# The expert dot products of a 1,024-token encoder block, each cut into two instructions

**Profiler page.** The page is one execution under the profiler, slowest core; times in us unless marked ns, Lnnn a source line. Parts: engine busy times, 40 slices in busy tenths (PEclk is TensorE's granted clock), DMA queues, the critical chain, the costliest instruction groups (busy, mean ns, idle before and its releaser), DMA issues.

```text
span 3909.3 us, 34740 instructions
## 1 busy us (share of the span) xinstructions
PE 2721.2 (70%) x11497; PEld 1367.3 (35%) x11497; DVE 2226.9 (57%) x5270; ACT 698.3 (18%) x1450; POOL 2392.5 (61%) x2069
## 2 busy tenths in 40 slices
PE   8986976765776557756676567756775667747777
PEld 5654434431433133322333243413342233313222
DVE  3124844486467755676459546765567645835443
ACT  2221222201120112101110112011211111102121
POOL 2202454357677666677677766766767757766774
PEclk9998998787888788877788788878887778869988
DMA  7116797679899988998899988998999889998995
GB/s 271 60 42 237 256 354 251 223 296 350 329 323 395 341 331 303 378 353 325 296 358 380 362 308 320 393 359 331 346 356 358 327 293 361 382 381 308 360 358 221
DMA packets 411833, 1229.21 MB, mean 314 GB/s; under 512 B 36312, under 2 KB 131080, under 8 KB 411528
## 3 DMA queue, kind: packets, MB, share of 16 engines
q0 software_dynamic: 294912, 1073.87, 73.8%
q1 hardware_dynamic: 113688, 143.51, 10.5%
q10 hardware_dynamic: 3056, 9.63, 0.6%
HBM read 1203.87 MB, written 22.99 MB: 314 GB/s over the span
## 4 chain that ended last, share of the span: by engine, by line
PE 28%; issue 22%; DVE 19%; DMA 12%; POOL 8%; another core or an unknown queue 7%; ACT 3%; DVEq 0%; SPq 0%; POOLq 0%; ACTq 0%
PE bank L1091 13%; PE expert_sum L1091 12%; DVE u_rows L2004 7%; DMA v_rows<-in_peer_v_dram,expert_id 5%; DMA w_query<-in_peer_w_query_dram 5%; POOL u_rows L654 4%; POOL v_rows L663 4%; PE bank L1094 2%; DMA u_rows<-in_peer_u_dram,expert_id 2%; DVE arena L1937 1%; DVE arena L1943 1%; DVE arena L1946 1%; DVE arena L1901 1%; DVE arena L1883 1%
## 5 line engine op out<-in xcount | busy, mean ns | idle before, releaser
L1091 PE MATMUL expert_sum<-v_rows,weight_diagonals 128*64 128x512 f32 x4096 | 1218.9, 730 | 664.7 <-issue 458.0
L654 POOL DMA_INDIRECT u_rows<-in_peer_u_dram,expert_id x1024 | 1179.2, 1152 | 806.7 <-DVE hidden L2004 407.3
L663 POOL DMA_INDIRECT v_rows<-in_peer_v_dram,expert_id x1024 | 1165.1, 1138 | 490.6 <-issue 306.4
L2004 DVE CUSTOM_DVE_ANT_0 u_rows<-u_rows,ffn_in 128x1024 f32<-128x1024 f32 x1024 | 1221.3, 1219 | 271.4 <-DMA u_rows<-in_peer_u_dram,expert_id 265.3
L1091 PEld LDWEIGHTS expert_sum<-v_rows,weight_diagonals 128*64 128x64 f32 x4096 | 326.7, 160 | 1329.9 <-issue 1314.7
L1091 PE MATMUL bank<-w_query,arena 128*128 128x256 f32 (+1 forms) x1088 | 327.0, 465 | 131.3 <-DMA w_query<-in_peer_w_query_dram 110.5
L1091 PEld LDWEIGHTS bank<-w_query,arena 128*128 128x128 f32 x1088 | 245.1, 231 | 236.0 <-DMA w_query<-in_peer_w_query_dram 132.5
L1091 PE MATMUL bank<-arena 128*128 128x128 f32 (+4 forms) x2176 | 266.6, 297 | 71.7 <-DVE arena L1760 31.4
L1091 PEld LDWEIGHTS bank<-arena 128*128 128x128 f32 (+3 forms) x2176 | 247.6, 203 | 138.1 <-issue 99.9
L1094 PE MATMUL bank<-constants,arena 128*128 128x128 f32 x952 | 164.4, 313 | 177.8 <-DVE arena L1750 61.4
L1988 DVE TENSOR_TENSOR expert_weight<-gelu,gate 128x4 f32<-128x4 f32 x256 | 40.4, 158 | 396.7 <-ACT gelu L693 210.6
(11 more groups left out here) (192 smaller groups left out, 2040.3 us busy)
## 6 DMA issues: line engine op xcount, KB each, us to landing
w_query<-in_peer_w_query_dram SPq DMA_DIRECT2D x64, 1024.0 KB
u_rows<-in_peer_u_dram,expert_id POOLq DMA_INDIRECT x1024
v_rows<-in_peer_v_dram,expert_id POOLq DMA_INDIRECT x1024
w_out_sb<-in_w_out_dram SPq DMA_DIRECT2D x2, 4096.0 KB, 20.1
w_query<-in_w_in_dram SPq DMA_DIRECT2D x12, 512.0 KB
conv_scratch<-w_query SPq DMA_DIRECT2D x12, 448.0 KB
arena<-conv_scratch SPq DMA_DIRECT2D x7, 768.0 KB
tok_scratch<-token_out ACTq DMA_DIRECT2D x7, 648.0 KB, 3.0
```

Of the source, the lines that this page charges most:

```text
L654: nc.gpsimd.indirect_dma_start(u_ring[:, j, :], None, table_u, bass.IndirectOffsetOnAxis(id_of(q, j), 0)).then_inc(u_landed[j], 16)
L663: nc.gpsimd.indirect_dma_start(v_ring[:, j, :], None, table_v, bass.IndirectOffsetOnAxis(id_of(q, j), 0)).then_inc(v_landed[j], 16)
L1091: return nc.tensor.matmul(out_, lhsT, rhs, start=start, stop=stop, **kw)
L2004: v.tensor_tensor_reduce(u_ring[:, j, :], u_ring[:, j, :], xb[:, j % NB, :], 1.0, 0.0, ALU.mult, ALU.add, hid[:, q % 2, j:j + 1]).then_inc ...
```

**Starting point.**

| | before |
|---|---|
| time, median of 3 runs | 3909.03 us (3904.14 to 3927.11) |
| the profiled execution: its time, its span | 3911.1 us, 3909.3 us |
| busy: PE, DVE, ACT, POOL | 70%, 57%, 18%, 61% of the span |
| first gather issued, last dot ended | 321.4 us, about 3862 us |
| DMA share and GB/s from 900 to 1,400 us | 0.95, 351 |
| the same from 1,650 to 1,680 us | 1.01, 378 |
| the same from 1,830 to 1,860 us | 0.71, 239 |
| DVE busy from 1,680 to 1,710 us | 27.50 of 30 us |

**Computes.**

```python
hid = jnp.einsum('thkd,td->thk', expert_u[eid], xb)        # 128 dot products of 1,024 columns per token
act = jax.nn.gelu(hid, approximate=False) * gate
return jnp.einsum('thk,thkd->td', act, expert_v[eid])
```

**Change tried.** A dot is two instructions of 512 columns, which write two partial sums; only the second signals `u_used`. After every fourth slot DVE waits for its own signal, adds the two partial sums of four slots, and signals the new semaphore `hid_ready`, for which gelu now waits. One semaphore of the start (`halo_saved`) is dropped, and ACT waits there for another of DVE's instead.

```diff
+            hid_half = sb(b_ctx, "hidden_halves", [P, 2, 2, G])
...
-                    act.wait_ge(u_used, q * G + cols.stop)
+                    act.wait_ge(hid_ready, 2 * q + half + 1)
                     f(gel[:, q % 2, cols], hid[:, q % 2, cols], ACT.Gelu).then_inc(gelu, 1)
...
-                act.wait_ge(halo_saved, 1)
+                act.wait_ge(a_conv_sum, CONV * NCT)
...
-                    v.tensor_copy(halo[:], conv0_in[:, :, P:P + CONV - 1]).then_inc(halo_saved, 1)
+                    v.tensor_copy(halo[:], conv0_in[:, :, P:P + CONV - 1])
...
                     dve.wait_ge(u_landed[j], (q + 1) * 16)
-                    v.tensor_tensor_reduce(u_ring[:, j, :], u_ring[:, j, :], xb[:, j % NB, :], 1.0, 0.0, ALU.mult, ALU.add,
-                                           hid[:, q % 2, j:j + 1]).then_inc(u_used, 1)
+                    for n in range(2):
+                        half = slice(n * D // 2, (n + 1) * D // 2)
+                        last = v.tensor_tensor_reduce(u_ring[:, j, half], u_ring[:, j, half], xb[:, j % NB, half], 1.0, 0.0,
+                                                      ALU.mult, ALU.add, hid_half[:, q % 2, n, j:j + 1])
+                    last.then_inc(u_used, 1)
+                    if j % GP == GP - 1:
+
+                        dve.wait_ge(u_used, q * G + j + 1)
+                        cols = slice(j + 1 - GP, j + 1)
+                        v.tensor_tensor(hid[:, q % 2, cols], hid_half[:, q % 2, 0, cols], hid_half[:, q % 2, 1, cols],
+                                        ALU.add).then_inc(hid_ready, 1)
                     yield
```

More of the change, by code:

```diff
@@ L151, in block_kernel @@
         halo_zero = signal("halo_zero")
-        halo_saved = signal("halo_saved")
         a_channels_mm = signal("a_channels_mm")
@@ L188, in block_kernel @@
         u_used = signal("u_used")
+        hid_ready = signal("hid_ready")
         u_landed = [signal(f"u_landed{u}") for u in range(G)]
```

**Outcome.** Slower: a run takes 2.9% more time than it did.

The change makes the kernel slower: 4,027.37 us (median of 10 runs, 4,013.03 to 4,050.87) against 3,918.67 us before (median of 10, measured beside it), a ratio of 1.029 with an interval of 1.025 to 1.032. All ratios here are made from fast runs alone, set against runs taken beside them, so that they can differ by about half a percent from the quotient of the two medians. The profiled execution after has a span of 4,028.4 us, 119 more than before.

What follows compares the result with a forecast made beforehand. It took DMA transfers, POOL's issue of gathers and DVE to run nearly abreast in the expert stage. 60 us credited to POOL against DVE's 45 us left a 15 us gain: 3,895 us, between 3,800 and 3,985.

Steps and rivals of the forecast that it cites:

- DVE gets some 140 us more work: Expert stage, DVE: 80 us for 1,024 more instruction starts, 40 for 256 adds, perhaps 20 waiting for its own signal.
- Only a third of it is paid for, 45 us: DVE's added work costs some 45 us, where DVE bounds, about a third of periods; transfers or PE bound most others.
- POOL's standing at running dots halves, 210 us go: Gathers stand some 0.2 us each until running dots end, 424 us over 2,048; half-length dots halve this, saving 210 us.
- 60 us of that are gained: Of POOL's 210 us saved on gathers, some 30%, 60 us, is credited because transfers are close to their limit.
- The transfers are close to their limit: Expert stage, DMA: 378 GB/s at a share of 1.01, so only part of POOL's saving is credited.
- The strongest way to the other side: Transfers already set the pace where POOL would win; DVE's 45 us and 35 from later gelus remain: 3,990 us.

**Why the prediction was wrong.**

The prediction said a small gain, 3,895 us; the kernel after takes 4,027 us, 2.9% more. The main cause is the split of the dots itself: with the split alone and the adds left out the kernel loses the same 2.9% (1.029, 1.022 to 1.036). Of that, about 1.5% went away when the two halves were shortened until a dot takes as long as before, so this much is the time that the second instruction adds on DVE; 1.2 to 1.4% remained in two such kernels, and how they arise is open.

- *DVE gets some 140 us more work.* Right: DVE is busy for 130 us more (2,226.9 to 2,356.6). A half dot starts 0.61 us after the one ahead of it, so that two take 1.22 us where one took 1.145. The Trainium skill, VectorE: DVE Perf Modes, in "Two Vector instructions with no wait between them", says that an operation which also writes out its accumulator is two instructions, the main one and an accumulator read; the trace agrees, with 2,048 reads of 82 ns beside the 2,048 half dots.
- *Only a third of it is paid for, 45 us.* This is the term that failed most, for what is added to the dots. With the split alone, DVE was busy for 83 us more and the whole 2.9% were lost. Shortening both halves took 73 us of busy DVE away and 1.5% (58 us) with it; a useless add of four columns behind each whole dot made DVE busy for 75 us more and cost 1.9% (74 us). By these two the price is some 0.8 to 1 us for a microsecond and not a third, with intervals of about half of that to either side. The adds are the exception: with whole dots they made DVE busy for 47 us more and cost nothing, for a reason that was not tried. The prediction took the periods in which DVE was not full as room. But POOL was waiting for DVE's dots to free slots (407 us before, 601 after), and DVE's dots stand in one fixed order with the serial front, so a longer dot delays whatever comes behind it; that this is the way it is paid is read from these waits and not tried by itself.
- *POOL's standing at running dots halves, 210 us go.* Right in mechanism, and larger: POOL was busy for 263 us less. In the trace before, 571 gathers began while a dot had at least 0.25 us still to run; they took 1,633 ns in the median, against 937 of a gather beside no DVE instruction, and 545 of them ended 0.81 us after that dot. After the change 352 met a half dot so and took 1,223 ns. The Trainium skill, SBUF — State Buffer, in "Who interferes with whom", says that a DVE instruction with two SBUF inputs contends with a GpSimd instruction that reads SBUF; the trace before agrees, for the dots and for others: of gathers that met a tensor_tensor with at least 0.25 us to run, 69 of 101 ended 0.81 us after it where both inputs lay in SBUF, and none of 35 where one lay in PSUM, the memory that TensorE writes to. Most of the exceptions, 24 of 32, met the one short addition that makes the candidate pairs.
- *60 us of that are gained.* Nothing of it is to be seen. POOL's waits for the dots, for PE's sums and for releases that the profile does not name grew by 380 us, which is the 263 us saved and the 119 us lost. (A gain could be hidden under the price of the second instruction; no run parts the two.) At DVE's old time per dot, with the faster gathers kept, the kernel was still 1.2 to 1.4% slower than before.
- *The transfers are close to their limit.* They were in single stretches (1.01 from 1,650 to 1,680 us), but they did not set the time: from 900 to 3,400 us their share fell from 0.93 to 0.90 as the kernel got slower.
- *The strongest way to the other side, 3,990 us: the transfers hold the pace, DVE costs 45 us, and later gelus 35.* The side came true, for other reasons. The later gelus cost nothing: with whole dots and the adds the kernel took 0.993 of the time before (0.988 to 0.997).
- *What the prediction left out:* a second dot instruction costs more than its time. With a dot of 940 columns and a dot of two columns behind it, at about DVE's old time, the loss was 0.8% (0.6 to 1.1); with two plain adds behind a dot of 850 columns none was seen (0.999), though DVE was busy for 29 us less there. How it costs is open. The traces with split dots show DVE standing for 0.4 to 4.8 us ahead of instructions that wait only for DVE itself, 56 us after the change, 11 before, 82 to 88 us with the halves at 476 columns. In these stands DVE's own signal comes late: 138 signals came 0.25 us or more after their instruction had ended, 206 us in all, against 16 and 26 us before, and 48 of the 138 were the dots' own, for which POOL and ACT wait. But the split alone, which loses as much as the whole change, shows 23 us of stands and 63 us of late signals, so neither is shown to be the measure of the loss. Whether the faster gathers have a part in it was not settled, since POOL was not brought back to its old pace: with halves of 476 columns and two memsets behind each gather, gathers that follow each other without a wait still started 1.24 us apart, and that kernel became 4.0% slower for a reason that is open too.

**What to carry to other kernels.**

An engine that is busy for 57% of the span can still charge most of each added microsecond. Here another engine waited for its results (407 us) and all its work stood in one fixed order, which is the likely reason; ask who waits for the instruction that gets longer, not how full the engine is. A faster engine gains only if what it waits for comes sooner as well: POOL got 263 us and waited 380 us more. Cutting a multiply-and-sum instruction in two cost more here than the time it added; a dummy instruction of the same kind, put behind the whole one, shows such a price before the rewrite.

**What was not expected of the hardware.**

- A second instruction of the dot's kind over two columns, in the place of 84 columns of the first, cost 0.8% of the kernel; two plain adds in the place of 174 columns, with DVE busy for 29 us less, cost nothing that was seen.
- DVE stood for up to several microseconds ahead of short instructions that waited only for its own semaphore (2.52 us, then 0.48, 0.52 and 0.49 us ahead of four instructions in a row after the change), 23 to 88 us in all in kernels with two dot instructions per slot and 2 to 11 us in the others. The signal itself came late: 2.50 us after its instruction had ended, for the first of the four.
- POOL ran a memset of 0.11 us between two gathers without making them later (1.24 us from start to start in the median with and without it), yet a second one, which left that pace as well, went with 1.040 of the time before in place of 1.012.
- A tensor_tensor with both inputs in SBUF held up a gather as the dots did (69 of 101 that met one with 0.25 us to run), and one with an input in PSUM never did (0 of 35).
